# Recurrences: half-width products split over the two halves of TensorE's columns

**Trace summary.** One profiled execution on the slowest core, in us unless ns is written; L12 is line 12 of the kernel. 1 busy time (PEld: TensorE's weight loads), 2 busy tenths in 40 slices (PEclk: granted clock), 3 DMA queues, 4 the chain that ended last, 5 costly groups with the idle time before them and its releaser, 6 DMA issues. The chain is left out here.

```text
span 3194.6 us, 36268 instructions
## 1 busy us (share of the span) xinstructions
PE 2845.0 (89%) x14373; PEld 2381.7 (75%) x14373; DVE 1519.8 (48%) x1580; ACT 1126.9 (35%) x1294; POOL 639.4 (20%) x553
## 2 busy tenths in 40 slices
PE   6997989999989996999879979998899199999993
PEld 5885858888868763888768969996678178888882
DVE  5997142222233334000032646664331489898986
ACT  5113041111112223111122523333122278787873
POOL 1000142222200004222102225555320201010102
PEclk9998999999999997999889978999898599999996
DMA  3111092222134412332131332211321399999995
GB/s 108 47 33 27 26 387 80 73 65 79 53 122 147 138 40 56 106 97 78 60 109 57 125 114 74 63 57 60 128 76 52 138 377 417 415 413 411 415 413 227
DMA packets 253521, 476.33 MB, mean 149 GB/s; under 512 B 16273, under 2 KB 178497, under 8 KB 228049
## 3 DMA queue, kind: packets, MB, share of 16 engines
q1 hardware_dynamic: 223296, 365.05, 32.2%
q0 software_dynamic: 21328, 78.48, 6.1%
q10 hardware_dynamic: 8769, 31.10, 2.4%
HBM read 382.99 MB, written 91.59 MB: 149 GB/s over the span
## 5 line engine op out<-in xcount | busy, mean ns | idle before, releaser
L3063 DVE TENSOR_TENSOR ex_w_lo<-xT,ex_w_hi 128x2048 fp32r<-128x2048 f32 x132 | 302.3, 2290 | 62.1 <-ACT ex_w_hi L3003 57.7
L3003 ACT ACTIVATE ex_w_hi<-xT 128x2048 fp32r<-128x2048 f32 x132 | 252.9, 1916 | 103.4 <-PE ps L104 57.8
L102 PE MATMUL ps<-hT_hi,ff_w_hi 128*128 128x512 f32 x704 | 277.4, 394 | 12.5 <-POOL hT_lo L218 12.5
L103 PE MATMUL ps<-hT_lo,ff_w_hi 128*128 128x512 f32 x704 | 276.0, 392 | 0.0
L104 PE MATMUL ps<-hT_hi,ff_w_lo 128*128 128x512 f32 x704 | 276.0, 392 | 0.0
L102 PE MATMUL ps<-ex_w_hi,ex_X_hi 128*128 128x512 f32 x528 | 211.0, 400 | 8.1 <-DVE ex_X_lo L3068 8.1
L104 PE MATMUL ps<-ex_w_hi,ex_X_lo 128*128 128x512 f32 x528 | 207.8, 394 | 0.0
L103 PE MATMUL ps<-ex_w_lo,ex_X_hi 128*128 128x512 f32 x528 | 207.3, 393 | 0.0
L102 PE MATMUL ps<-hT_hi,ga_w_hi 128*128 128x512 f32 x448 | 176.8, 395 | 2.9 <-POOL hT_lo L218 2.9
L103 PE MATMUL ps<-hT_lo,ga_w_hi 128*128 128x512 f32 x448 | 176.1, 393 | 0.0
L104 PE MATMUL ps<-hT_hi,ga_w_lo 128*128 128x512 f32 x448 | 175.9, 393 | 0.0
(11 more groups left out here) (465 smaller groups left out, 6737.7 us busy)
## 6 DMA issues: line engine op xcount, KB each, us to landing
xT<-in_w_up_dram SPq DMA_DIRECT2D x66, 1024.0 KB, 9.3
ex_raw<-in_w_gate_dram SPq DMA_DIRECT2D x64, 1024.0 KB, 8.9
xT<-in_w_down_dram SPq DMA_DIRECT2D x64, 1024.0 KB, 9.7
scr_y<-ff_zero POOLq DMA_DIRECT2D x1, 24576.0 KB, 77.3
dn_w<-in_w_down_dram SPq DMA_DIRECT2D x44, 512.0 KB, 3.6
scr_y<-ex_yo POOLq DMA_DIRECT2D x33, 512.0 KB, 8.4
ga_w<-in_w_in_dram SPq DMA_DIRECT2D x28, 512.0 KB, 4.0
ff_w<-in_w_gate_dram SPq DMA_DIRECT2D x22, 512.0 KB, 3.8
```

Source lines behind the costliest of these rows:

```text
L102: pe.matmul(out, w_hi, x_hi, start=start, stop=False)
L103: pe.matmul(out, w_hi, x_lo, start=False, stop=False)
L3003: act.activation(w.hi[:, n % PART, :], raw[n % RAW], ACT.Copy).then_inc(rounded, 1)
L3063: dve.tensor_tensor(w.lo[:, n % PART, :], raw[n % RAW], w.hi[:, n % PART, :], ALU.subtract).then_inc(split, 1)
```

**Old kernel.**

| | us |
|---|---|
| median of 3 runs | 3197.51 (3197.45 to 3197.83) |
| profiled execution, its own time | 3196.35 |
| its span | 3194.6 |
| PE busy over the span | 2845.0 (89%) |
| DVE busy over the span | 1519.8 (48%) |
| matmuls of the half-width line (L2155), first and last start | 1896.6 to 2193.1 |

**Task.**

```python
def hgrn2_chunk(S, inp):           # recurrence "a"
    q, k, v, logf = inp
    b = jnp.cumsum(logf, axis=1)
    decay = jnp.exp(jnp.where(incl[None, :, :, None, None], b[:, :, None] - b[:, None, :], -jnp.inf))
    attn = jnp.einsum('bthk,bshk,btshk->bhts', q, k, decay)
    ...

def gdn_chunk(S, inp):             # recurrence "g"
    ...
    L = jnp.where(strict, beta[..., :, None] * ratio * jnp.einsum('bhtk,bhsk->bhts', k, k), 0.0)
    rhs = jnp.concatenate([beta[..., None] * v, (beta * jnp.exp(G))[..., None] * k], axis=-1)
    sol = lax.linalg.triangular_solve(jnp.eye(C, dtype=L.dtype) + L, rhs,
                                      left_side=True, lower=True, unit_diagonal=True)
    ...
```

**Change tried.** A half-width product is issued for each head as two matmuls, one for stationary columns 0 to 63 and one for 64 to 127, which write the lower and the upper 64 partitions of the bank. At level 7 `product` computes only partitions 64 to 127 and the other two (`spread_y`, `a_level`) only partitions 0 to 63; VectorE then copies or updates only these. The last matmul of each half signals, so that the four semaphores concerned count twice.

```diff
--- before.py
+++ after.py
@@ -1585,6 +1585,8 @@
     TOP_META = META.bit_length() - 1
     N_MASKED = 5
 
+    TWICE = ("p", "dx", "dy", "alev")
+
     TIMES = dict(
         in_f=(48, 64), in_v=(16, 16),
         kk=(1, 1), kq=(0, 1), tk=(1, 1), tv=(1, 1), tm=(1, 1), p=(3, 6), dx=(2, 5), dy=(3, 6), alev=(0, 8),
@@ -1661,7 +1663,8 @@
             first, each = TIMES[name]
             if c < 0 or (c == 0 and first == 0):
                 return
-            eng.wait_ge(ev[name], (0 if c == 0 else first + (c - 1) * each) + (k or (first if c == 0 else each)))
+            count = (0 if c == 0 else first + (c - 1) * each) + (k or (first if c == 0 else each))
+            eng.wait_ge(ev[name], 2 * count if name in TWICE else count)
 
         def wait_in_a(eng, c):
 
@@ -2001,6 +2004,11 @@
 
                 def product(c, lev):
                     wait(dve, "p", c, lev - 1)
+                    if lev == TOP:
+                        rows = slice(P // 2, P)
+                        dve.tensor_copy(Pm[rows, lev - 2, :, 0:P // 2], K.ps[rows, 5, 0:N4].rearrange(
+                            "p (h n) -> p h n", h=HEADS)).then_inc(ev["pm"], 1)
+                        return
                     dve.tensor_tensor(sides_by_head(Pm[:, lev - 2], lev)[0], packed_by_head(K.ps[:, 5, 0:N4], lev),
                                       mask_by_head(packed(lower[:, lev - 2, :], lev), lev), ALU.mult).then_inc(ev["pm"], 1)
 
@@ -2015,6 +2023,12 @@
                     wait(dve, "dy", c, lev - 1)
                     wait(dve, "y", c, lev - 1)
                     right = sides(Y2[:, c % 2], lev)[1]
+                    if lev == TOP:
+                        rows = slice(0, P // 2)
+                        right = Y2[rows, c % 2, :, P // 2:P]
+                        dve.tensor_tensor(right, right, K.ps[rows, 7, 0:N4].rearrange("p (h n) -> p h n", h=HEADS),
+                                          ALU.subtract).then_inc(ev["y"], 1)
+                        return
                     dve.tensor_tensor(right, right, packed(K.ps[:, 7, 0:N4], lev), ALU.subtract).then_inc(ev["y"], 1)
 
                 def right_side(t):
@@ -2148,13 +2162,24 @@
                                              stop=(n == len(terms) - 1))
                     return last
 
-                def half_columns(b, lev, lhsT, rhs, side):
+                def half_columns(b, lev, lhsT, rhs, side, done):
+
+
 
                     for h in range(HEADS):
-                        out = K.ps[:, b, h * (P // 2):(h + 1) * (P // 2)]
-                        last = pe.matmul(packed(out, lev), lhsT[:, h, :], side_of(rhs[:, h, :], lev, side), start=True,
-                                         stop=True)
-                    return last
+                        for rows in (slice(0, P // 2), slice(P // 2, P)):
+                            out = K.ps[rows, b, h * (P // 2):(h + 1) * (P // 2)]
+                            last = pe.matmul(packed(out, lev), lhsT[:, h, rows], side_of(rhs[:, h, :], lev, side),
+                                             start=True, stop=True)
+                            if h == HEADS - 1:
+                                last.then_inc(ev[done], 1)
+
+                def quarter(b, rows, lhsT, rhs, side, done):
+
+                    for h in range(HEADS):
+                        out = K.ps[rows, b, h * (P // 2):(h + 1) * (P // 2)]
+                        last = pe.matmul(out, lhsT[:, h, rows], side_of(rhs[:, h, :], TOP, side)[:, 0, :], start=True, stop=True)
+                    last.then_inc(ev[done], 2)
 
                 def turn(b, x):
                     for h in range(HEADS):
@@ -2163,22 +2188,28 @@
 
                 def product(c, lev):
                     wait(pe, "x", c, lev - 1)
-                    half_columns(5, lev, LT2[:, c % 2], X2[:, c % 2], 0).then_inc(ev["p"], 1)
+                    if lev == TOP:
+                        quarter(5, slice(P // 2, P), LT2[:, c % 2], X2[:, c % 2], 0, "p")
+                    else:
+                        half_columns(5, lev, LT2[:, c % 2], X2[:, c % 2], 0, "p")
 
                 def spread_x(c, lev):
                     wait(pe, "pm", c, lev - 1)
                     wait(pe, "y", c, lev - 1)
                     if lev < tops(c):
-                        half_columns(6, lev, Y2[:, c % 2], Pm[:, lev - 2], 0).then_inc(ev["dx"], 1)
+                        half_columns(6, lev, Y2[:, c % 2], Pm[:, lev - 2], 0, "dx")
 
                 def spread_y(c, lev):
-                    half_columns(7, lev, Pm[:, lev - 2], Y2[:, c % 2], 1).then_inc(ev["dy"], 1)
+                    if lev == TOP:
+                        quarter(7, slice(0, P // 2), Pm[:, lev - 2], Y2[:, c % 2], 1, "dy")
+                    else:
+                        half_columns(7, lev, Pm[:, lev - 2], Y2[:, c % 2], 1, "dy")
 
                 def a_level(c, lev):
                     if lev == 0:
                         wait_in_a(pe, c)
                         wait(pe, "arect", c - 1, 1)
-                        heads(0, (k_a2[:, c % 2], q_a2[:, c % 2])).then_inc(ev["alev"], 1)
+                        heads(0, (k_a2[:, c % 2], q_a2[:, c % 2])).then_inc(ev["alev"], 2)
                         return
                     if lev == 1:
                         wait(pe, "arect", c - 1, 2)
@@ -2186,7 +2217,10 @@
                         wait(pe, "mask", c, lev - 1)
                     wait(pe, "kqs", c, lev)
                     x = KQ[:, step_of(c, lev) % 3]
-                    half_columns(lev % 2, lev, x, x, 1).then_inc(ev["alev"], 1)
+                    if lev == TOP:
+                        quarter(lev % 2, slice(0, P // 2), x, x, 1, "alev")
+                    else:
+                        half_columns(lev % 2, lev, x, x, 1, "alev")
 
                 def k_by_k(n):
                     wait_in_kg(pe, n)
```

**Estimate beforehand.** TensorE was taken to bound the recurrences, busy 239.65 of 250 us. The widest level's 10.7 us plus a third to a half of VectorE's waits (62.6 and 9.2 us) were put at about 33 us: 3165 us, range 3128 to 3207.

**Effect.** The kernel now needs 1.0% less time.

The changed kernel takes 3163.86 us (3162.38 to 3166.59, 4 runs) against 3197.48 before: 33.6 us less, a ratio of 0.9896 with the interval 0.9879 to 0.9913. The profiled execution took 3164.79 us, its span is 3163.0.

The account below looks back on a forecast made before the run.

Parts of the forecast that it names:

- the saving at the widest level: Level 7 of the recurrences: three products a chunk keep one half, 24 products each about 0.45 us shorter, 10.7 us.
- a third to a half of VectorE's 71.8 us of waits: Recurrences: the share of VectorE's waits for half-width products, 62.6 and 9.2 us, that the split would give back.
- Loads set the pace: Half-width products on TensorE: time follows columns loaded, 0.86 ns a column, about 55 ns for 64 columns.
- Side by side at 55 in 100: Half-width products: two halves load and stream together, 0.5 to 0.65 us each, 40 to 65 us of TensorE; 55 in 100.
- needs its 173 us of work: VectorE, 1930 to 2180 us: busy for 173.12 of 250 us, work the change would not shorten.
- main case: Half-width products: both halves run side by side, a product falling to 0.5 to 0.65 us; 55 in 100.
- The slower side: Some 100 width changes empty the array, 20 to 27 us, less 10.7, ending near 3210 us; slower 22 in 100.
- serial halves: Half-width products: the two halves run one after the other and cost what they did before; 30 in 100.

**Why the prediction was right, and where it was not.**

The prediction was 3165 us, faster with 68 in 100; measured are 3163.86. The direction and the main mechanism hold. That the total is met within 2 us is in part luck: one term under it failed (the saving at the widest level), two were left out (the clock, and VectorE's own work, which grew), and the sum did not follow its own terms: 10.7 us for the widest level and a third to a half of VectorE's 71.8 us of waits make 35 to 47 us and not the 33 it gave.

**Main cause.** The kernel gained 33.6 us (3163.9 from 3197.5) because the half-width products of the recurrences, above all those below the widest level, became about half as long: their two column halves load and stream side by side, 16 half loads in 0.55 us where 8 whole ones took 0.97, one product every 0.46 us and not every 0.89. Two runs show it: with each split product issued twice, so that it took 0.93 us, the kernel took 3197.6 us, the whole gain gone; with the halves of four heads issued one after the other, a product took 0.74 us and the kernel 3170.6.

**Loads set the pace, 55 ns for 64 columns: right.** That was worked out from loads of 8 and 128 columns. Six loads of a single half, at the widest level of the changed kernel, last 0.42 us, one of them 0.14: (0.42 - 0.14) / 5 = 56 ns.

**Side by side at 55 in 100, 0.5 to 0.65 us a product: the case held, the size was too long.** It is 0.46 us, half of 0.89 with nothing lost. "Tiles operate independently" (the Trainium skill, TensorEngine Tiling (Array Packing), Key Properties): this case's trace agrees, by the 0.55 us for 16 loads.

**VectorE gives back only its waits, a third to a half of 71.8 us, and needs its 173 us of work: the cap is right, the work was not fixed.** TensorE was busy for 57.8 us less in the stage, and the stage became 29.5 us shorter; TensorE's saving is thus not handed on in full. VectorE's waits for these products were 72.3 (for X) and 15.8 us (for Pm) over the whole stage and are 49.8 and 4.1: 34.2 less, 39%. With its other waits VectorE is idle for 43.1 us less. But its busy time rose from 195.8 to 209.4 us for the same 475 instructions, 13.6 us that the sum did not have, and 43.1 less 13.6 is the 29.5. One of the longer instructions could be followed. Y's first subtraction takes 1.3 us where an instruction of GpSimd has started just before it and 0.69 us where VectorE starts first. Why each of the others grew was not isolated.

**The widest level, 10.7 us "nearly all on the path": this step failed.** Halving that level alone measured 7.0 us (3189.7). Beside the split it brought nothing: with the widest level whole the kernel took 3155.4 us, 8.5 less (the intervals of the two ratios overlap). A lone half has eight loads at 56 ns, 0.45 us, and a whole product side by side takes 0.46, so once the halves run together a single half saves next to nothing. The two single halves that follow each other at this level, with the change to whole-width work behind them, take 0.90 us; the same two products whole take 1.08. The prediction added a saving that its own main case had used up. That the kernel with the level whole is even faster is put down to two things: in six of seven chunks VectorE's subtraction of 128x512 starts ahead of GpSimd and takes 0.69 us, not 1.3, and behind three of six waits of 3.0 us the clock stayed full, which it did behind none in the changed kernel. Why it stayed full there is open.

**What the sum lacked: the clock, with both signs.** At the start of the stage the kernel before ran at a granted clock of 0.63 (1890 to 1930 us), at the 1.2 GHz level (0.50) from 1890 to 1905 and 1920 to 1930 us, where a product took 1.7 us; the changed kernel had 0.96. Identity matmuls added to the kernel before at that place brought 8.5 us (3189.4). Later the sign turns: with shorter products TensorE waits up to 3.0 us for the state at each chunk, the clock falls behind each of the six waits of that length, and the next products run at half pace. Five filler products in that wait brought the changed kernel to 3153.3 us, 10.5 less (here too the intervals overlap, slightly). So perhaps 6 of the 13.9 us that the change gained between the first product of the stage and the second attention mask come through the clock. That stretch took 53.7 us before, 39.8 changed, 47.2 with the identity matmuls and also 47.2 with the products issued twice, each in one profiled execution; with only the widest level halved, where the clock was low for longer, it took 56.9. Why the clock is up earlier with the split was not isolated. The four other runs with split products have it full from 1900 to 1930 us but for at most two windows of 5 us, that with the products issued twice among them, and the one with only the widest level halved has it at 0.50 there for most of the time.

**The slower side, changes of width at 0.2 to 0.27 us: the mechanism is real, the price nearly so, the link to serial halves wrong.** The change costs 0.16 us into whole-width work and 0.20 out of it, also with the halves side by side. The kernel with each split product issued twice fits this but does not tell it apart: its chunk takes 36.6 us against 35.3. An estimate from the rows gives 1.7 us more: 22 products 0.04 us longer (0.9), 12 changes at 0.18 (2.2), less three single halves 0.45 shorter (1.4). In the changed kernel, where TensorE is idle for part of a chunk, what the changes cost in the end was not measured. That changing the mode drains TensorE (the Trainium skill, TensorEngine Tiling (Array Packing), Key Properties) agrees with these 0.16 and 0.20 us.

**What to carry to other kernels.**

Where loads set TensorE's pace and the moving side is as narrow, split the stationary columns in two and alternate the halves instruction by instruction; don't issue one half after the other, and don't expect a saving from dropping a half besides, as side by side the whole product takes hardly longer. Sum what an engine saves only up to the waits of the engine behind it, and remember that the work of that engine can grow when it meets a neighbour. Then ask where the faster engine will newly wait: if its clock falls in that wait, part of the saving is lost again, and cheap work placed there is worth trying (an earlier update on the other engine may serve too; no run here tried it). Before adding up the terms of a change, check that one does not assume what another has removed.

**What the runs showed of the hardware.**

- Two column halves, alternating, run at twice the pace of either: 16 loads of 64 columns in 0.55 us. Issued one half after the other they overlap only at the seams, by two or three loads, and a product takes 0.74 us. In its list of what overlaps, the Trainium skill (TensorE: Matmul & The Clock Gate, The mechanism) has loads overlap with matmuls in flight only when the row groups differ; ahead of the list it adds loads into the background weight buffer. Here both halves use all 128 rows, and 16 loads start within 0.46 us while each matmul is shown for 0.22 us (its end is modelled): differing row groups are not needed, and the measurement decides.
- A change between 128- and 64-column work costs 0.16 us in one direction and 0.20 in the other.
- Half pace (0.43 us for a pair that takes 0.22) followed each of the changed kernel's six waits of 3.0 us, but only three of the six such waits of the kernel with the widest level whole, and two of the six of 1.5 to 1.6 us of the kernel before. With filler work ahead of it the wait was down to 0.73 us and the clock stayed at 1.00 (1930 to 2160 us). So the length of the wait alone does not tell whether the clock falls.
- A VectorE subtraction of 128x512 from SBUF took 0.69 us where it started 0.17 us ahead of a GpSimd instruction, whose own time was then 1.22 us, and 1.3 us where it started 0.07 us behind one, which then took 0.85.
